# Strassen-Winograd sums in the first SwiGLU of an eight-core encoder trunk

**Profiler page.** How to read it: one execution, slowest core, us unless ns; L and a number is a source line. 1 busy time by engine, 2 the same in 40 slices (tenths; PEclk the granted TensorE clock), 3 DMA queues, 4 the chain that set the end, 5 groups by cost and what they waited for, 6 DMA issues and landing times.

```text
span 875.8 us, 14869 instructions; the slowest of 8 cores (873.0 to 875.8 us)
## 1 busy us (share of the span) xinstructions
PE 837.8 (96%) x6302; PEld 803.7 (92%) x6302; DVE 407.1 (46%) x690; ACT 354.2 (40%) x549; POOL 321.3 (37%) x196
## 2 busy tenths in 40 slices
PE   7999999789999999999999999999999988789998
PEld 7999899689899999999999999999999978678886
DVE  4434476776726432222222222101131496589897
ACT  5541322535623322322233223222222475578785
POOL 3532443433325334434444444344374353130000
PEclk8999999989999999999999999999999999899999
DMA  8522222200003232222222222234222240979995
GB/s 243 167 73 66 73 60 86 73 25 1 1 26 120 73 90 81 96 97 97 75 95 97 97 79 85 85 112 129 89 94 100 88 147 25 286 255 319 344 316 186
DMA packets 29261, 101.77 MB, mean 116 GB/s; under 512 B 3362, under 2 KB 3618, under 8 KB 29090
## 3 DMA queue, kind: packets, MB, share of 16 engines
q1 hardware_dynamic: 28656, 99.46, 35.5%
q10 hardware_dynamic: 540, 1.37, 0.5%
HBM read 100.29 MB, written 0.52 MB: 115 GB/s over the span
## 4 chain that ended last, share of the span: by engine, by line
PE 71%; DVE 8%; ACT 2%; issue 1%; DVEq 0%; ACTq 0%
PE PS L434 23%; PE PS L436 23%; PE PS L435 23%; DVE lo_ring L1596 1%; DVE stat L1573 1%; PE PS L731 1%; DVE stat L1793 1%; DVE x_lo L1584 0%; DVE q_lo L1723 0%; DVE stat L1574 0%; DVE stat L1572 0%; DVE q_rope L1718 0%; PE PS L951 0%; DVE stat L1794 0%; PE PS L1048 0%
## 5 line engine op out<-in xcount | busy, mean ns | idle before, releaser
L1479 POOL TENSOR_TENSOR lo_ring<-raw_ring,hi_ring 128x1024 fp32r<-128x1024 f32 (+1 forms) x101 | 243.8, 2416 | 335.2 <-ACT hi_ring L1093 335.2
L434 PE MATMUL PS<-x_hi,lo_ring 128*128 128x264 f32 x992 | 286.8, 289 | 5.4 <-DVE lo_ring L1596 4.3
L1093 ACT ACTIVATE hi_ring<-raw_ring 128x1024 fp32r<-128x1024 f32 (+1 forms) x136 | 140.9, 1040 | 364.8 <-PE PS L436 360.1
L436 PE MATMUL PS<-x_hi,hi_ring 128*128 128x264 f32 x992 | 284.2, 287 | 0.0
L435 PE MATMUL PS<-x_lo,hi_ring 128*128 128x264 f32 x992 | 283.9, 286 | 0.0
L434 PEld LDWEIGHTS PS<-x_hi,lo_ring 128*128 128x128 f32 x992 | 188.8, 190 | 6.6 <-DVE lo_ring L1596 4.6
L435 PEld LDWEIGHTS PS<-x_lo,hi_ring 128*128 128x128 f32 x992 | 189.8, 191 | 0.1
L436 PEld LDWEIGHTS PS<-x_hi,hi_ring 128*128 128x128 f32 x992 | 189.6, 191 | 0.0
L435 PE MATMUL PS<-u_lo,hi_ring 128*128 128x264 f32 x352 | 100.2, 285 | 0.0
L436 PE MATMUL PS<-u_hi,hi_ring 128*128 128x264 f32 x352 | 99.9, 284 | 0.0
L434 PE MATMUL PS<-u_hi,lo_ring 128*128 128x264 f32 x352 | 99.8, 283 | 0.0
(11 more groups left out here) (282 smaller groups left out, 1524.4 us busy)
## 6 DMA issues: line engine op xcount, KB each, us to landing
raw_ring<-in_weights SPq DMA_DIRECT2D x126, 512.0 KB, 3.6
late_hi<-in_weights SPq DMA_DIRECT2D x24, 512.0 KB, 9.2
late_lo<-in_weights SPq DMA_DIRECT2D x24, 512.0 KB, 9.6
raw_ring<-in_weights SPq DMA_DIRECT2D x12, 384.0 KB, 3.0
hT<-in_hT SPq DMA_DIRECT2D x8, 264.0 KB, 8.8
key_table<-in_key_rope ACTq DMA_DIRECT2D x1, 1060.0 KB
y<-y_out SPq DMA_DIRECT2D x2, 256.0 KB, 2.1
line<-in_line_rope SPq DMA_DIRECT2D x1, 264.0 KB, 11.4
```

The lines of the kernel that those rows point to most:

```text
L434: T.matmul(out, a_lo, b_hi, start=first, stop=False)
L436: return T.matmul(out, a_hi, b_hi, start=False, stop=last)
L1093: A.activation(parts_of(n)[0], raw_of(n), ACT.Copy).then_inc(w_rounded, 1)
L1479: G.tensor_tensor(parts_of(n)[1], raw_of(n), parts_of(n)[0].bitcast(F32), ALU.subtract).then_inc(w_split, 1)
```

**Old kernel.**

| what | value |
|---|---|
| median of 3 timed runs | 880.14 us (877.35 to 880.51) |
| profiled execution, its own time | 877.82 us |
| its span on the slowest core (2) | 875.8 us |
| PE, PEld busy | 837.8, 803.7 us (96%, 92%) |
| DVE, ACT, POOL busy | 407.1, 354.2, 321.3 us |
| stage of the 44 steps of w1 and w3 | about 297 to 555 us |

**Reference program.**

```python
def swiglu(h, w1, w3, w2):            # w1, w3: 1024 x 2816, w2: 2816 x 1024
    return (jax.nn.silu(h @ w1) * (h @ w3)) @ w2

for l in range(2):
    hn = rms_norm(h, mix_norm_g[l])
    if l % 2 == 0:                    # latent attention (4 heads) beside a gated convolution
        h = h + mla_conv_mixer(hn, ...)
    else:                             # grouped-query attention, 8 query heads, 2 key heads
        h = h + gqa_axial_mixer(hn, ...)
    h = h + swiglu(rms_norm(h, ffn_norm_g[l]), ffn_w1[l], ffn_w3[l], ffn_w2[l])
return h[:, 16:]
```

**Modification.** The first 4 gate and up chunks of w1 and w3 (8 steps) stay as they were. The other 36 pieces become 18 groups of two pieces: a 2x2 block matrix of 256 output features by 1024 inputs, times x as 2x2 blocks (512 inputs, 264 positions), with Winograd's variant of Strassen's scheme. That is 7 products of 4 chunks (84 matmuls of 264 columns), each in a PSUM bank of its own, where two steps had 96. For it:
- VectorE makes the scaled x (with gain and row scale), its four sums, and their lo parts, during the first 8 steps; ScalarE rounds them.
- Per group GpSimd makes the weight sums S1 and S3, in instructions of 256 columns; VectorE makes S2 and S4 and all lo parts of the weights, which in these pieces was GpSimd's work; VectorE also adds the products up from PSUM.
- GpSimd's splits of the first stage, and of the 8 plain steps, are done in fourths of a piece.

Elsewhere: the rotated part of a query in layer 0 is written back to PSUM and split there, not through a tile in SBUF; the reciprocal root has 7 instructions after its seed, not 9; sums for queries are read earlier and scaled later; part of the first output projection moves into the attention's tail on TensorE; x is rounded and split for all 8 chunks during that projection; and in both attentions some roundings, splits and value products change their order.

```diff
     pieces = [("in", Q_RANK + P * e) for e in range(CKV)] + [("in_rope",)] + [("in", P * e) for e in range(CQ)]
     pieces += [("uk",)] + gates[:3] + [("uv",)] + gates[3:] + [("uq", hd) for hd in range(HEADS0)]
     pieces += [("out0", m) for m in range(KC)]
-    pieces += [("up0", w, f) for f in range(FC) for w in range(2)]
+    pieces += [("up0", w, f) for f in range(PLAIN) for w in range(2)]
+    pieces += [("up0", w, PLAIN + 2 * p + i) for p in range(PAIRS) for w in range(2) for i in range(2)]
     pieces += [("down0", m, i) for m in range(KC) for i in range(3)]
     pieces += [("k1", i) for i in range(2)] + [("q1", 0, i) for i in range(2)] + [("v1", i) for i in range(2)]
...
 
         x_squares = over("x_squares", [3, PAD], F32, "E", silu_at)
+
+        x0_hi, x0_lo = over("x0_hi", [KC, LEN], F32R, "U", 8 * LEN), over("x0_lo", [KC, LEN], F32R, "U", 26 * LEN)
+        t_hi, t_lo = over("t_hi", [4, 4, HALF], F32R, "x_hi_space"), over("t_lo", [4, 4, HALF], F32R, "x_lo_space")
+        b2_hi, b2_lo = over("b2_hi", [2, 4, HALF], F32R, "E", 0), over("b2_lo", [2, 4, HALF], F32R, "E", 8 * HALF)
+        b1_hi, b1_lo = over("b1_hi", [4, HALF], F32R, "U", 20 * LEN), over("b1_lo", [4, HALF], F32R, "U", 42 * LEN)
+        tmp_x, tmp_t = over("tmp_x", [2, 4, HALF], F32, "U", 34 * LEN), over("tmp_t", [2, 4, HALF], F32, "U", 38 * LEN)
+        fast_space = over("fast_space", [6 * LEN], F32, "E", silu_at)
+        first_parts = fast_space[:, :].rearrange("p (i t) -> p i t", i=3)
+        parts, gc, uc = (fast_space[:, 2 * LEN * i:2 * LEN * (i + 1)].rearrange("p (i t) -> p i t", i=n) for i, n in enumerate((4, 2, 2)))
 
 
         u_top = [0]
...
+
+        def fast_pieces(g):
+            first = N_FAST + 2 * g
+            return first, first + 1
+
+        def fast_slot(slot):
+
+            size = 512 if slot == 3 else SLOT
+            return hi_ring[:, slot * SLOT:slot * SLOT + size], lo_ring[:, slot * SLOT:slot * SLOT + size]
+
+        def fast_raw(g, slot):
+            if slot == 3:
+                return line[:, 0:512]
+            return raw_of(fast_pieces(g)[1 if slot == 2 else 0])
...
+            def fast_product(bank, slot, half, xh, xl):
+
+                hi, lo = fast_slot(slot)
+                for k in range(4):
+                    at = slice(512 * half + k * P, 512 * half + (k + 1) * P)
+                    last = product(PS[:, bank, 0:HALF], hi[:, at], lo[:, at], xh[:, k, :], xl[:, k, :], k == 0, k == 3)
+                last.then_inc(fast_used, 1)
+
+            pe.wait_ge(xop_split, 12)
+            for g in range(GROUPS):
+                pe.wait_ge(fast_split, 4 * g + A_DONE)
+                if g:
+                    pe.wait_ge(c_added, 4 * (g - 1) + C11_MADE)
+                else:
+                    pe.wait_ge(up_drained, 2 * PLAIN - 1)
+                fast_product(BANK_M1, 0, 0, b1_hi, b1_lo)
+                if g == 0:
+                    pe.wait_ge(up_drained, 2 * PLAIN)
+                fast_product(BANK_M2, 0, 1, b2_hi[:, 0], b2_lo[:, 0])
+                pe.wait_ge(fast_split, 4 * g + B_DONE)
+                fast_product(BANK_M6, 1, 0, t_hi[:, 1], t_lo[:, 1])
+                if g:
+                    pe.wait_ge(c_added, 4 * (g - 1) + C22_MADE)
+                fast_product(BANK_M5, 3, 0, t_hi[:, 0], t_lo[:, 0])
+                pe.wait_ge(fast_split, 4 * g + C_DONE)
+                fast_product(BANK_M7, 2, 0, t_hi[:, 2], t_lo[:, 2])
+                fast_product(BANK_M3, 1, 1, b2_hi[:, 1], b2_lo[:, 1])
+                fast_product(BANK_M4, 2, 1, t_hi[:, 3], t_lo[:, 3])
...
+            def round_blocks(k):
+                act.wait_ge(xn_made, 2 * k + 2)
+                A.activation(b1_hi[:, k, :], tmp_x[:, k % 2, 0, :], ACT.Copy).then_inc(xop_rounded, 1)
+                A.activation(b2_hi[:, :, k, :], tmp_x[:, k % 2, 2:4, :], ACT.Copy).then_inc(xop_rounded, 1)
+
+            def round_sums(k):
+                act.wait_ge(t_made, 3 * k + 3)
+                A.activation(t_hi[:, :, k, :], tmp_t[:, k % 2, :, :], ACT.Copy).then_inc(xop_rounded, 1)
+
+            def round_fast(g, slot):
+
+                if g:
+                    act.wait_ge(fast_used, 7 * (g - 1) + LAST_OF_SLOT[slot])
+                else:
+                    act.wait_ge(w_used, UP0_DONE[4 + slot])
+                if slot == 0:
+                    _, semaphore, count = raw_slot(fast_pieces(g)[0])
+                    act.wait_ge(semaphore, count)
+                elif slot == 1:
+                    act.wait_ge(fast_summed2, 2 * g + S4_MADE)
+                else:
+                    act.wait_ge(fast_summed, 2 * g + (S3_MADE if slot == 2 else S1_MADE))
+                A.activation(fast_slot(slot)[0], fast_raw(g, slot), ACT.Copy).then_inc(fast_rounded, 1)
...
+            def copy_m1(g):
+                act.wait_ge(fast_used, 7 * g + 1)
+                if g:
+                    act.wait_ge(c_added, 4 * (g - 1) + C11_MADE)
+                else:
+                    act.wait_ge(silued, PLAIN)
+                A.activation(parts[:, 3, :], PS[:, BANK_M1, 0:HALF], ACT.Copy).then_inc(m1_copied, 1)
+
+            def silu_pair(p):
+                act.wait_ge(c_added, 4 * (2 * p) + C22_MADE)
+                A.activation(gc[:, :, :], gc[:, :, :], ACT.Silu).then_inc(silued, 1)
+
+            def round_u_pair(p):
+                act.wait_ge(u_ready, PLAIN + p + 1)
+                A.activation(u_hi[:, PLAIN + 2 * p:PLAIN + 2 * p + 2, :], uc[:, :, :], ACT.Copy).then_inc(u_rounded, 1)
+
+            for g in range(GROUPS):
+                p, w = divmod(g, 2)
+                round_fast(g, 2)
+                copy_m1(g)
+                if w:
+                    silu_pair(p)
+                if g + 1 < GROUPS:
+                    round_fast(g + 1, 0)
+                else:
+                    round_piece(N_DOWN)
+                if g and not w:
+                    round_u_pair(p - 1)
+                if g + 1 < GROUPS:
+                    round_fast(g + 1, 3)
+                    round_fast(g + 1, 1)
+                else:
+                    round_piece(N_DOWN + 1)
+            round_piece(N_DOWN + 2)
+            round_u_pair(PAIRS - 1)
 
 
...
             def split_quarter(n, i):
 
-                at = slice(i * 256, (i + 1) * 256)
-                pool.wait_ge(w_rounded, n + 1)
+                at = slice(i * width(n) // 4, (i + 1) * width(n) // 4)
+                pool.wait_ge(w_rounded, rank(n) + 1)
                 done = G.tensor_tensor(parts_of(n)[1][:, at], raw_of(n)[:, at], parts_of(n)[0][:, at].bitcast(F32), ALU.subtract)
                 if i == 3:
                     done.then_inc(w_split, 1)
...
-                    split_piece(piece + AHEAD)
+                    for part in range(4):
...
+            def sum_first(g):
+
+                first, second = (raw_of(n) for n in fast_pieces(g))
+                for n in fast_pieces(g):
+                    _, semaphore, count = raw_slot(n)
+                    pool.wait_ge(semaphore, count)
+                if g:
+                    pool.wait_ge(fast_summed2, 2 * (g - 1) + S2_MADE)
+                    pool.wait_ge(fast_split, 4 * (g - 1) + D_DONE)
+                for i in range(2):
+                    at = slice(256 * i, 256 * (i + 1))
+                    done = G.tensor_tensor(line[:, at], second[:, 256 * i:256 * (i + 1)], second[:, 512 + 256 * i:512 + 256 * (i + 1)], ALU.add)
+                done.then_inc(fast_summed, 1)
+                pool.wait_ge(fast_summed, 2 * g + S1_MADE)
+                for i in range(2):
+                    at = slice(256 * i, 256 * (i + 1))
+                    done = G.tensor_tensor(second[:, at], first[:, at], second[:, at], ALU.subtract)
+                done.then_inc(fast_summed, 1)
+
+            for n in range(out0 + AHEAD, N_FAST):
+                if n < N_FAST - 2 * PLAIN:
+                    split_piece(n)
+                else:
+                    for i in range(4):
+                        split_quarter(n, i)
+            for g in range(GROUPS):
+                sum_first(g)
...
-                for _ in range(3):
-                    link(V.tensor_tensor(t, out, out, ALU.mult))
-                    link(V.scalar_tensor_tensor(t, t, -0.5, v, ALU.mult, ALU.mult))
-                    link(V.scalar_tensor_tensor(out, t, 1.5, out, ALU.add, ALU.mult))
+                link(V.tensor_tensor(t, out, out, ALU.mult))
+                link(V.tensor_tensor(t, t, v, ALU.mult))
+                link(V.scalar_tensor_tensor(t, t, -10.0 / 3, t, ALU.add, ALU.mult))
+                link(V.scalar_tensor_tensor(out, t, 5.0, out, ALU.add, ALU.mult))
+                link(V.tensor_tensor(t, out, out, ALU.mult))
+                link(V.scalar_tensor_tensor(t, t, -0.5 * 0.375 ** 3, v, ALU.mult, ALU.mult))
...
+                V.scalar_tensor_tensor(pair(step), pair(step), gain(G_QR), halves(line[:, :]), ALU.mult, ALU.mult).then_inc(q_rotated, 1)
+                dve.wait_ge(q_rotated, hd + 1)
```

(214 more changed lines are left out.)

123 lines of the change are left out of this document (66 added, 57 removed).

**After the run.** Change in run time: -3.7%.

| kernel | median us | runs, us | ratio to before |
|---|---|---|---|
| before | 878.75 | 877.0 to 880.5 (4) | |
| changed | 849.04 | 841.03, 848.56, 849.52, 851.46 | 0.9632 (0.9559 to 0.9704) |
| changed, once more, before at 879.12 | 841.02 | 839.41, 841.01, 841.03, 871.70 | 0.9563 (0.9535 to 0.9592) |

The change makes the kernel faster, by 30 us in the first measurement and by 38 us in the second; they differ because in three of the first four runs one pair of cores has a mean granted clock of 0.957 to 0.966, where the other six have 0.984 or more. In some executions of either kernel the cores of one die run at a lower clock and the time is longer; the ratios leave such executions out (851.46 and 871.70 above, and further down 894.38 with the new order of layer 1 alone and 960.74 of the kernel before).

A forecast was written before the change was run, and what follows sets the result against it. The prediction took TensorE to bound the first SwiGLU, with VectorE needing about as much time. From 880 us it took 20 for the groups and 6 for idle time elsewhere, giving 854 us, 80% between 843 and 870.

The forecast's parts named there:

- TensorE sets the stage, and a group lasts 10.5 us: First SwiGLU: 26 us of matmuls removed, groups of 10.2 to 11.0 us, 10.5 likely, instead of 11.6, giving back 20 us.
- VectorE is nearly full, and GpSimd costs 0.3 to 0.8 us a group through it: In the groups: VectorE's own work about 9.5 us, 0.7 waiting for ScalarE, and 0.3 to 0.8 behind GpSimd.
- Everything else gives about 6 us: In and before both attentions: shorter GpSimd waits, shorter roots and new orders return about 6 us of TensorE's idle time.
- VectorE becomes the bottleneck, 894 us: Rival in the groups: splits wait for GpSimd and ScalarE, 12.7 us a group, kernel near 894 us; slower given 0.06.
- The total, 854 us: Whole kernel: 880 - 20 - 6 = 854 us, 80% between 843 and 870; faster given 0.89.

The follow-up runs named there:

- run 168: Not a follow-up run but a count: from 150 to 180 us TensorE ran 168 matmuls in the kernel before, and 197 in the kernel without Strassen's scheme.

**Why the prediction was right in its main step and too low in another.**

The gain has two causes of about equal weight: idle time of TensorE taken out of the attentions and projections (22.5 us), and fewer matmuls in a stage that TensorE sets (17.0 us). With all cores at one clock the kernel went from 879.1 to 841.0 us. With all 44 steps plain, and x rounded and split as before, but the rest of the change in place, it took 858.05 us against 880.51: the smaller parts are worth 22.5 us, and the scheme with its preparation of x 17.0.

- **TensorE sets the stage, and a group lasts 10.5 us.** Right. The forecast was 10.2 to 11.0, the 18 groups took 190 us, 10.55 each, where two plain steps take 11.6. Of the 26 us in matmuls taken out, 18.6 came back in the stage; the forecast was 20.
- **VectorE is nearly full, and GpSimd costs 0.3 to 0.8 us a group through it.** Right in mechanism, and in size at the low end. VectorE is busy for 43.5 of 50 us. With most of GpSimd's weight sums left out, 32 columns in place of 512, a group took 10.26 us, 0.3 less; with the sums in instructions of 512 columns instead of 256 it took 10.9 us and the kernel 846.8 us. VectorE's weight sum S4, both inputs in SBUF, took 685 ns with GpSimd's sums left out, 834 in the changed kernel and 1334 with the instructions of 512 columns. In the changed kernel's groups neither VectorE nor ScalarE waited for a result of GpSimd by the profile, so it is not that GpSimd's sums come too late. The Trainium skill, page SBUF — State Buffer, section "Who interferes with whom", says that a VectorE instruction with two SBUF inputs contends with a GpSimd instruction that reads SBUF, and that one with at most one SBUF input, outside VectorE's 2-port modes, doesn't. The traces agree: one of the additions of a PSUM and an SBUF input, 528 columns, took 698, 692 and 698 ns in the same three kernels.
- **What was left out: the plain steps ahead of the groups.** The forecast has no cost for them. While VectorE makes the sums of x, GpSimd's fourths of a split took 1.24 us on core 2 between 290 and 330 us, and 0.76 us in the kernel without the scheme; TensorE waited 2.9 us for those splits, which it did not do there. Behind the longest of these waits, 2.3 us, 15 matmuls started 0.22 us apart instead of 0.12, at the lower of the clock's two levels (1.2 GHz; the granted clock from 320 to 330 us is 0.83), which is 1.5 us more. Against that, TensorE no longer waited 2.0 us for x and its row scale. So from the end of the first output projection to the end of the down projection the scheme is worth 17.7 us (390.1 us without it, 372.4 with it), not the 18.6 of its groups.
- **Everything else gives about 6 us.** Wrong: this term was mis-sized, it measured 22.5 us. The new order of layer 1's attention alone gave 11.9 us (868.63 against 880.51). I had counted 12.3 us of idle time in two windows, of 30 and 20 us, and supposed that half of it would stay; over the whole span TensorE stood idle for 38 us before (875.8 less 837.8). The list of its waits from 675 to 800 us, in layer 1, summed to 14.7 us, 4.3 of it in two waits and 3.4 in one, and the new order left 6.7. The granted clock behind them, 0.83 to 0.91 over 20 us on the eight cores, went to 1.00 as well; that is an estimated 1.8 to 3.4 us and fits the rest. The shorter root was worth 2.2 us (860.23 against 858.05), 3.8 by the ratios to the kernel before, as the two were measured on different chips. The other 7 to 8 us lie ahead of the feed-forward part of layer 0: the first output projection ended 6.4 us earlier (286.3 us, slowest core, against 292.7), and between 150 and 180 us TensorE ran 197 matmuls and had run 168. Which of the smaller parts brought them stays open; it was hardly GpSimd's fourths, as the 18 groups started no later when GpSimd's splits ahead of them were whole (338.1 us, against 336.7 and 338.1 on two cores of the changed kernel).
- **VectorE becomes the bottleneck, 894 us.** This did not happen: even with GpSimd's instructions whole a group stayed at 10.9 us, below the 11.6 of two plain steps.
- **The total, 854 us.** The measured 849.0 lies inside the range, partly by chance. On cores 2 and 3 of the profiled execution the granted clock was 0.81 from 735 us on, so the 512-column matmuls took 432 ns instead of 393, and core 2 ended at 847.7 us while core 0 ended at 836.9. Without that the kernel takes 841 us, just outside the range of 843 to 870 on the fast side, because of the term of 6 us. The forecast was near because misses ran against each other: 16 us too little for the smaller parts, against 3 us too much for the scheme and no loss of 8 us by the clock of a pair of cores.

**What to carry to other kernels.**

Before a stage's matmuls are exchanged for additions, add up the other engines' work per group with measured durations, and add something for VectorE's and GpSimd's sums over SBUF side by side (0.3 us a group here); keep GpSimd's instructions there short. Whole ones cost 5.8 us here, and the loss lay in the 18 groups, with 512 columns in place of 256; 1024 columns in the stages before cost nothing that the trace shows. Look at the preparation ahead of such a stage as well. Then read the list of single waits of the busiest engine outside that stage: a changed order adds no work, and 11.9 us came from that alone. Look at the granted clock behind each long wait, as it can add to the wait.

**What the runs showed of the hardware that was not expected.**

A pair of cores can lose clock alone. In the execution of 849.52 us cores 2 and 3 have a mean granted clock of 0.960 and 0.962 and the other six 0.986 to 0.990; in the one of 848.56 us it is cores 0 and 1, at 0.963 and 0.966. Two windows of the same work, core 2 and then core 0 of the execution of 849.52 us:

```profile
775.00:795.00 20.00, 20.00 (x80) 16.57 (x79) 16.53 (x17) 14.55 (x17) 0.00 (x0) 0.81 1.00 336
```

```profile
776.00:796.00 20.00, 20.00 (x89) 16.10 (x88) 18.50 (x20) 16.62 (x20) 0.00 (x0) 1.00 0.99 340
```

TensorE is busy all the time in both, and ran 80 matmuls on core 2 where it ran 89 on core 0. Core 2 had a clock of 1.00 through the groups, the down projection and the attention before it; it fell between 725 and 735 us, with TensorE busy for all of these 10 us, and stayed at 0.81 to the end.

GpSimd also suffers from VectorE: its instructions of 256 columns took 1.24 us while VectorE made the sums of x, and 0.76 without them.
